# The prompt's compressed attention units: where the mask, the scaling and the first exponential are done

### What does this kernel compute?

```python
def _masked_softmax(s, mask):
    s = jnp.where(mask, s.astype(jnp.float32), NEG)
    m = jnp.max(s, axis=-1, keepdims=True)
    e = jnp.where(mask, jnp.exp(s - m), 0.0)
    return e / jnp.maximum(jnp.sum(e, axis=-1, keepdims=True), 1e-30)
...
    s = jnp.einsum('btgrd,bngd->btgrn', q, comp[:, :, 0]) * scale
    p = _masked_softmax(s, (cend[None, :] <= qpos[:, None])[None, :, None, None, :])
    o_c = jnp.einsum('btgrn,bngd->btgrd', p.astype(q.dtype), comp[:, :, 1])
...
    o = g[..., 0:1] * o_c + g[..., 1:2] * o_s + g[..., 2:3] * o_w
```

### What does the change do?

For a compressed unit TensorE first writes the mask (now in bf16) into the banks of the scores, as identity times mask, one matmul per bank; the scores accumulate onto it. VectorE takes the maximum straight from PSUM and subtracts it in two instructions that also bring the scores to SBUF. TensorE turns the exponentials as they are, without the factor gate over sum. VectorE computes the factor as before and multiplies it into the values, four instructions that write `nsa`, in place of ScalarE's two copies. ScalarE's copies of key 3 come after the first exponential instead of ahead of it.

```diff
@@ -122,7 +122,7 @@
         new_mask = own("new_mask", [TS, 2, TS], BF16)
         causal = own("causal", [P, P], BF16)
         ident_b = own("ident_b", [P, P], BF16)
-        cmp_mask = own("cmp_mask", [P, NT, PC])
+        cmp_mask = own("cmp_mask", [P, NT, PC], BF16)
         cmp_any = own("cmp_any", [P, NT])
         NVEC = 3 * KC + KC + KC
         PER = 2 * 2 * QT
@@ -461,7 +461,6 @@
         heads_weighed = sem("heads_weighed")
         heads_added = sem("heads_added")
         cmp_added = sem("cmp_added")
-        cmp_made = sem("cmp_made")
         pcomp_v_zero = sem("pcomp_v_zero")
         scores = sem("scores")
         peaks = sem("peaks")
@@ -1205,6 +1204,10 @@
                 if n >= 2:
                     pe.wait_ge(probs_made, n - 1)
                 if kind == "cmp":
+                    for h in range(2):
+                        pe.matmul(ps[:, b + h, 0:R // 2 * NT * PCW].rearrange("p (m t n) -> p m t n", t=NT, n=PCW)[:, :, :, 0:PC],
+                                  ident_b[:], cmp_mask[:].unsqueeze(1).to_broadcast([P, R // 2, NT, PC]),
+                                  start=True, stop=False, skip_group_check=True)
                     for mm in range(R // 2):
                         for tt in range(NT):
                             for h in range(2):
@@ -1212,7 +1215,8 @@
                                 parts = slice(h * d, (h + 1) * d)
                                 last = pe.matmul(ps[:, b + h, at0:at0 + PC],
                                                  qT[parts, g * (R // 2) + mm, tt * P:(tt + 1) * P],
-                                                 pcomp_k[parts, g * PC:(g + 1) * PC], start=True, stop=True)
+                                                 pcomp_k[parts, g * PC:(g + 1) * PC], start=False, stop=True,
+                                                 skip_group_check=True)
                 else:
                     for h in range(2):
                         parts = slice(h * d, (h + 1) * d)
@@ -1226,10 +1230,7 @@
             def turn_probs(n):
 
                 kind, g, m, t, s = units[n]
-                if kind == "cmp":
-                    pe.wait_ge(cmp_made, cmp_upto[n])
-                else:
-                    pe.wait_ge(probs_made, n + 1)
+                pe.wait_ge(probs_made, n + 1)
                 if n >= 1:
                     pe.wait_ge(probs_out[0], n)
                     pe.wait_ge(probs_out[1], full_upto[n - 1])
@@ -1690,8 +1691,6 @@
             act.wait_ge(job_out[1], count[1])
             act.activation(gates[:, 0:NT], kv[:, 0:NT, 2 * KV:], ACT.Sigmoid)
             act.activation(gates[0:NS, NT], kv[0:NS, NT, 2 * KV:], ACT.Sigmoid).then_inc(gates_made, 1)
-            copy_keys(act, act.copy, 3)
-
             for n in range(NU + 4):
                 if 2 <= n < NU + 2 and units[n - 2][0] == "full":
                     t = units[n - 2][3]
@@ -1713,16 +1712,12 @@
                                                   accum_out=total[:, m, t, s, h:h + 1])
                     last.then_inc(probs_made, 1)
                 if n == 0:
+                    copy_keys(act, act.copy, 3)
                     copy_keys(act, act.copy, 4)
                 if 3 <= n < NU + 3:
                     kind, g, m, t, s = units[n - 3]
                     done = full_upto[n - 3] // 2 + 2 * cmp_upto[n - 3]
-                    if kind == "cmp":
-                        for half in range(2):
-                            act.wait_ge(values, done - 1 + half)
-                            act.copy(nsa[:, 2 * half:2 * half + 2, g * R * d:(g + 1) * R * d],
-                                     ps[:, 6 + half, :].rearrange("p (t c) -> p t c", t=2)).then_inc(cmp_added, 1)
-                    elif s == 1:
+                    if s == 1:
                         act.wait_ge(values, done)
                         act.copy(heads_t[(full_upto[n - 3] // 2 - 1) % 2][:].rearrange("p s q -> p (s q)"), ps[:, 6, 0:2 * P])\
                            .then_inc(heads_out, 1)
@@ -2133,21 +2128,21 @@
                     b = n % 2 * 2
                     if kind == "cmp":
                         every = probs[n % 2][:, 0].rearrange("p (a n) -> p a n", n=PCW)
-                        rows = every[:, :, 0:PC]
                         if n >= 2:
                             dve.wait_ge(probs_turned, n - 1)
                         dve.memset(every[:, :, PC:PCW], 0.0)
                         dve.wait_ge(scores, n + 1)
+                        own_step.done(dve.tensor_reduce(
+                            cshift[:].rearrange("p (h a) -> p h a", h=2),
+                            ps[:, b:b + 2, 0:R // 2 * NT * PCW].rearrange("p h (a n) -> p h a n", n=PCW)[:, :, :, 0:PC], AX, ALU.max))
                         for h in range(2):
                             by_head = every.rearrange("p (t h) n -> p h t n", h=R)
+                            most = cshift[:, h * R // 2 * NT:(h + 1) * R // 2 * NT].rearrange("p (m t) -> p m t", t=NT)
                             last = dve.tensor_tensor(
                                 by_head[:, h:R:2, :, 0:PC],
                                 ps[:, b + h, 0:R // 2 * NT * PCW].rearrange("p (m t n) -> p m t n", t=NT, n=PCW)[:, :, :, 0:PC],
-                                cmp_mask[:].unsqueeze(1).to_broadcast([P, R // 2, NT, PC]), ALU.add)
-                        own_step.done(last)
-                        own_step.done(dve.tensor_reduce(cshift[:], rows, AX, ALU.max))
-                        dve.tensor_tensor(rows, rows, cshift[:].unsqueeze(2).to_broadcast([P, NT * R, PC]), ALU.subtract)\
-                           .then_inc(peaks, 1)
+                                most.unsqueeze(3).to_broadcast([P, R // 2, NT, PC]), ALU.subtract)
+                        last.then_inc(peaks, 1)
                     else:
                         dve.wait_ge(scores, n + 1)
                         dve.tensor_reduce(peak[n % 2][:], ps[:, b:b + 2, 0:(t + 1) * P], AX, ALU.max, negate=True)\
@@ -2178,8 +2173,6 @@
                     gate = gates[:, 0:NT, 3 * R * g:3 * R * (g + 1)].rearrange("p t (h a) -> p t h a", a=3)[:, :, :, 0]
                     own_step.done(dve.tensor_tensor(cshare[:].rearrange("p (t h) -> p t h", h=R),
                                                     cshare[:].rearrange("p (t h) -> p t h", h=R), gate, ALU.mult))
-                    dve.tensor_tensor(rows, rows, cshare[:].unsqueeze(2).to_broadcast([P, NT * R, PC]), ALU.mult)\
-                       .then_inc(cmp_made, 1)
                 if n == 2:
                     copy_keys(dve, dve.tensor_copy, 5)
                 if n >= 4 and n - 4 < NU and units[n - 4][4] == 1:
@@ -2191,6 +2184,18 @@
                                       ps[:, 7, 0:2 * P].rearrange("p (h s c) -> p h s c", h=2, c=d),
                                       share[j % 2][:].rearrange("p s h -> p h s").unsqueeze(3).to_broadcast([P, 2, 2, d]),
                                       ALU.mult).then_inc(heads_weighed, 1)
+                if n >= 3 and n - 3 < NU and units[n - 3][0] == "cmp":
+                    g = units[n - 3][1]
+                    done = full_upto[n - 3] // 2 + 2 * cmp_upto[n - 3]
+                    for half in range(2):
+                        dve.wait_ge(values, done - 1 + half)
+                        for tt in range(2):
+                            a0 = (2 * half + tt) * R
+                            last = dve.tensor_tensor(
+                                nsa[:, 2 * half + tt, g * R * d:(g + 1) * R * d].rearrange("p (h c) -> p h c", c=d),
+                                ps[:, 6 + half, tt * R * d:(tt + 1) * R * d].rearrange("p (h c) -> p h c", c=d),
+                                cshare[:, a0:a0 + R].unsqueeze(2).to_broadcast([P, R, d]), ALU.mult)
+                        last.then_inc(cmp_added, 1)
 
             for c in range(2):
                 dve.wait_ge(gate_turned, c + 1)
```

### Where does the old version spend its time?

One profiled execution on the slowest core, in us unless ns is written; L12 is line 12 of the kernel. 1 busy time (PEld: TensorE's weight loads), 2 busy tenths in 40 slices (PEclk: granted clock), 3 DMA queues, 4 the chain that ended last, 5 costly groups with the idle time before them and its releaser, 6 DMA issues.

```text
span 703.5 us, 13573 instructions
## 1 busy us (share of the span) xinstructions
PE 662.7 (94%) x5517; PEld 468.0 (67%) x5517; DVE 376.7 (54%) x701; ACT 239.7 (34%) x649; POOL 151.6 (22%) x297
## 2 busy tenths in 40 slices
PE   2999999999999999998998999979899999999996
PEld 1898797999767786655655555556676666664442
DVE  2887876688523511324666676664555544324443
ACT  1021143223200001013675766724333333773211
POOL 7721222100004440000054543421112111000000
PEclk9999999999999999999899999999999999999998
DMA  9999996540014223003540013551766868511121
GB/s 224 313 386 349 377 398 237 188 170 1 1 28 128 61 90 99 1 1 104 235 185 2 1 46 137 181 198 51 269 208 224 289 221 282 187 51 54 60 95 55
DMA packets 39874, 108.79 MB, mean 155 GB/s; under 512 B 6556, under 2 KB 19915, under 8 KB 39717
## 3 DMA queue, kind: packets, MB, share of 16 engines
q1 hardware_dynamic: 29352, 56.87, 23.4%
q0 software_dynamic: 9280, 50.34, 20.5%
q10 hardware_dynamic: 1181, 0.72, 0.4%
HBM read 102.58 MB, written 11.59 MB: 162 GB/s over the span
## 4 chain that ended last, share of the span: by engine, by line
PE 88%; DVE 6%; ACT 3%; issue 1%; DMA 1%; POOL 0%; POOLq 0%; ACTq 0%; DVEq 0%
PE ps L1000 19%; PE ps L1193 9%; PE ps L1493 8%; PE ps L1158 8%; PE ps L1330 5%; PE ps L1219 4%; PE ps L1267 4%; PE ps L1243 4%; PE ps L1411 3%; PE ps L1395 3%; PE ps L1343 2%; DVE top L2253 2%; PE ps L1356 2%; PE ps L948 2%; PE ps L1222 1%
## 5 line engine op out<-in xcount | busy, mean ns | idle before, releaser
L1000 PE MATMUL ps<-xd,w 128*128 128x192 f32 (+1 forms) x512 | 94.9, 329 | 0.1
L1000 PEld LDWEIGHTS ps<-xd,w 128*128 128x128 f32 x512 | 85.5, 192 | 1.7 <-DVE xd L1902 1.5
L1894 DVE STREAM_TRANSPOSE xt<-cache 128x768 f32<-128x768 f32 x64 | 62.2, 973 | 27.7 <-PE ps L1000 26.1
L1193 PE MATMUL ps<-wcols,hT 128*128 128x384 f32 (+1 forms) x192 | 65.4, 497 | 0.0
L1330 PE MATMUL ps<-zw,hT 128*128 128x256 f32 x256 | 63.5, 388 | 1.6 <-ACT z_gate L1748 0.9
L1902 DVE TENSOR_TENSOR xd<-xt 128x768 f32<-128x768 f32 x64 | 58.7, 917 | 2.7 <-PE ps L1000 2.7
L2153 DVE TENSOR_REDUCE peak<-ps 128x2 f32<-128x1024 f32 (+3 forms) x48 | 39.4, 822 | 33.9 <-PE ps L1222 33.8
L1493 PE MATMUL ps<-w_o,mixT 128*128 128x512 f32 x128 | 55.8, 594 | 0.0
L1000 PE MATMUL ps<-xt,w_both 128*128 128x192 f32 x256 | 54.9, 338 | 0.5 <-DVE xt L1894 0.5
L1711 ACT ACTIVATE probs<-ps,peak 128x512 f32<-128x512 f32 (+3 forms) x96 | 49.8, 525 | 16.1 <-DVE peak L2153 15.2
L1193 PEld LDWEIGHTS ps<-wcols,hT 128*128 128x128 f32 x192 | 36.0, 190 | 25.5 <-issue 9.5
(11 more groups left out here) (360 smaller groups left out, 1045.2 us busy)
## 6 DMA issues: line engine op xcount, KB each, us to landing
wcols<-in_w_ada SPq DMA_DIRECT2D x6, 2048.0 KB, 12.0
win_rows<-in_state_win_kv SPq DMA_DIRECT2D x8, 768.0 KB
out<-in_state_win_kv SPq DMA_DIRECT2D x1, 6048.0 KB
zw<-in_w_in SPq DMA_DIRECT2D x4, 1024.0 KB, 6.5
wcols<-in_w_in SPq DMA_DIRECT2D x2, 1536.0 KB, 9.9
w_o<-in_w_out SPq DMA_DIRECT2D x1, 3072.0 KB, 10.6
w<-in_phi_w SPq DMA_DIRECT2D x16, 128.0 KB, 5.2
x_rows<-in_x_prompt SPq DMA_DIRECT2D x1, 2048.0 KB, 16.9
```

What stands on the lines that cost most here:

```text
L1000: last = pe.matmul(out, w[:, k, :], x[:, k * G:(k + 1) * G, 0:width], start=(s == 0 and k == 0), stop=(s == JP - 1), skip_group_check=True)
L1193: last = pe.matmul(ps[:, job_bank[j], 0:width], hT[:, c, t * P:(t + 1) * P], w[:, c, col:col + width], **flags)
L1894: dve.transpose(xt[n % NXT][:].rearrange("p x e (s c) -> p (e s) x c", c=32), rows).then_inc(rows_turned, 1)
```

### How fast was the old version?

| what | before |
|---|---|
| time, median of 3 (lowest, highest) | 706.38 us (705.92, 706.53) |
| the profiled execution: time, span | 705.21 us, 703.5 us |
| TensorE matmuls, busy | 662.7 us, 94% |
| TensorE weight loads, busy | 468.0 us, 67% |
| VectorE, busy | 376.7 us, 54% |
| ScalarE, busy | 239.7 us, 34% |
| GpSimd, busy | 151.6 us, 22% |
| TensorE's share of the chain that ended last | 88% |
| 326 to 345 us (1st compressed unit): PE, DVE, ACT busy | 16.26, 11.78, 11.22 of 19 us |
| 368 to 390 us (2nd compressed unit): PE, DVE, ACT busy | 19.45, 14.64, 12.32 of 22 us |
| 390 to 414 us (full units alone): PE, DVE, ACT busy | 23.87, 15.41, 17.12 of 24 us |
| TensorE waiting for VectorE's scaled probabilities (L2181) | 3.2 us in 3 waits |

### What did the forecast say?

VectorE's queue was taken to bound the few microseconds around a compressed unit. Second and third units gain 3.8 us together, the first 0.2: 706.4 - 4.0 = 702.4 us, range 700.9 to 704.6.

### Faster or slower?

The edit saved 0.9% of the run time.

The changed kernel took 698.70 us (median of 4, 697.72 to 702.76), the kernel before 706.15 us (median of 4, 705.36 to 706.53): 7.45 us less, a ratio of 0.991 with a 95% interval from 0.9884 to 0.9937. It is faster, by nearly twice the 4.0 us that were forecast.

A forecast was written before the change was run, and what follows sets the result against it.

The forecast's parts named there:

- Turning the probabilities unscaled: Second and third compressed units: TensorE's 2.2 us wait for VectorE's scaling goes; with the mask's move, 1.9 us gained in each.
- its next limit: Second compressed unit: the following turn needs VectorE's copy of the unit, ending near 380.6, so it starts near 380.9, not 382.85.
- The mask on TensorE: Compressed units: two subtractions of about 0.4 us replace two mask additions, the 0.68 subtraction goes; mask matmuls give back about 0.25.
- The four multiplications cost nothing: After the values in compressed units: they replace ScalarE's copies where VectorE stood idle before its next peak, so no cost.
- The way to the other side: VectorE's multiplications, 1.7 us, delay its next peak in three units: 5.1 lost against 4.0 gained, 707.8 us; chance of slower 0.06.
- The first unit, 0.2 us: First compressed unit: the first exponential comes earlier, but the same scores wait for key 3's copies; gain 0 to 0.8, say 0.2.
- The gain reaches the end: After the compressed units: TensorE carries the rest of the chain, so the 4.0 us should reach the kernel's end.

### Why was the prediction right in size for two units and too small for the first?

The main cause of the measured 7.45 us: the attention became 7.03 us shorter, taken in three stretches, each from the first matmul of one compressed unit to that of the next (the third to the last transposing of the heads). The second and third stretch gave 3.7 us, which was forecast, and the first gave 3.3, where 0.2 was forecast. The first unit's 3.3 us comes from moving two copies of ScalarE, those of key 3, behind the first exponential. With these copies put back alone the kernel took 701.93 us instead of 698.70, and the first stretch 43.18 us instead of 39.71. With this move alone made in the kernel before, the kernel took 703.63 us, a ratio of 0.996 (0.9941 to 0.9979), and the first stretch 40.11 us instead of 43.03.

- **Turning the probabilities unscaled, right in size, its next limit not shown.** The forecast was that TensorE no longer waits for VectorE's scaling and that the next turn (the transposing of the next unit's probabilities) is then held by VectorE's copy of the compressed unit; with the mask's move it came to 1.9 us in each of two units. Measured: the next turn came 2.0 us sooner after the unit's first matmul (11.1 for 13.1 us), and the stretches became 1.94 and 1.77 us shorter. With the unscaled turn alone in the kernel before they became 1.46 and 1.53 us shorter, and the kernel took 701.16 us. The copy ended at 11.0 us, about where it was forecast, but TensorE's own matmuls ahead of the turn ended there too, and the chain that ended last went through VectorE's next peak, ScalarE's exponentials and its copy of the heads. So it is in part luck that the turn came when the forecast, which counted the copy alone, had it.
- **The mask on TensorE, about right.** Two matmuls were priced at 0.25 us and took 0.22 on the chain. Adding this part to the unscaled turn shortened the two stretches by another 0.5 and 0.4 us.
- **The four multiplications cost nothing, right.** They took 1.62 us in each unit, after the values, and nothing of TensorE waited for them. The way to the other side, that they hold up VectorE's next peak in three units, did not come true. Its sum had a slip: 706.4 with 5.1 lost and 4.0 gained is 707.5 us and not 707.8.
- **The first unit, 0.2 us: this step failed, it measured 3.3.** The argument was that the first exponential comes earlier but the next scores then wait for the copies instead. They did wait for the copies, 0.79 us for 2.48. Two things were missed. One is ScalarE's load of the exponential's table, 1.28 us, which stood in the trace of the kernel before at 331.58 us. Behind the copies it lay between them and the exponential; with nothing but waits between the sigmoids and the exponential it ran at once, 2.45 us before the exponential started. In all the next scores started 1.37 us sooner after the unit's first matmul (5.55 for 6.92). In the kernel before, loading the table early with the copies left in place made it 1.28. The other is TensorE's clock: after its 2.48 us of waiting the granted clock was 0.50 for some 7 us; after the change it stayed at 1.00. With the same wait filled with 16 transposes that nobody reads the clock stayed at 1.00 too, the scores started no sooner, and the stretch was still 1.63 us shorter: that is what the fall cost. The kernel's time does not resolve so little (705.31 us against 706.28, ratio 0.9972 to 1.0015). 1.37 and 1.63 are 3.0 of the 3.3; the rest was not taken apart.
- **The gain reaches the end, right on the whole.** The medians kept 7.45 us. The first profiled execution showed only 2.5 us of span, as it began the attention 1.2 us later and then lost 3.3 us in the sample stage, which follows the attention and where the clock fell to means of 0.92 and 0.91 over two stretches of 20 us.

On the table load the Trainium skill, "ScalarE: Activation LUTs", section "What ACT_TABLE_LOAD costs", states about 1283 ns for the load and about 2.66 us for a whole switch with its drain. The load's 1.28 us agree with every trace here; taking the switch off the chain was worth 1.28 us, not 2.66, and in the kernel before the exponential began 0.01 us after the load ended.

On the clock, the Trainium skill, "TensorE: Matmul & The Clock Gate", section "What's actually happening", says that "the default state is throttled, and activity releases the throttle" and names half and full rate as the two states. The traces agree on the two rates: around the first unit, microseconds that lie wholly inside the fall show 0.50, all others outside its edges 1.00.

Open: what exactly decides the fall and its length. In the kernel before with the copies moved, TensorE waited 1.49 and then 0.53 us and the clock stayed at 1.00; with the table loaded early it waited 1.19 and then 0.48 us and the clock fell. With the probabilities turned unscaled and nothing else changed it waited the same 2.48 us, but the fall was about half as long and the first stretch took 41.29 us; so the 3.3 us hold for a fall as long as that of the kernel before.

Open too is whether the falls in the sample stage belong to the change. The one trace of the kernel before has none from 480 to 520 us; the trace of after and the six of the experiments have one or more, among them those of the kernel before with nothing but the 16 transposes or the early load added. Other executions of the kernel before ran at a lower mean clock than its trace: 0.988 in the slowest of twenty (709.37 us), 0.993 in the trace (705.21 us), 0.995 in the fastest (703.35 us). So in some executions it spends more time at the lower rate than its trace shows, though where is not on record. Nor is the clock shown to be the whole of these differences: one execution of the kernel before took 707.51 us at 0.995, and with the two copies put back one step of the sample stage took 20.01 us at a granted clock of 1.00, against 18.81 in the kernel before.

### What carries over to other kernels?

Look for a table load between the last work of ScalarE that is early and the first that is awaited: an unrelated copy in between can keep 1.28 us of loading on the path, and moving the copy behind the exponential takes it off. Where TensorE stands still on the chain, read the granted clock of the next ten microseconds before pricing the wait: here a wait of 2.48 us cost another 1.63 in slow matmuls. When an operand's scaling can move behind the matmul, the price to check is not the multiplication, which found idle time, but what the engine's next release then waits for.

### What did the hardware show that was not expected?

A fall of the clock over some 7 us at half rate cost 1.63 us of the stretch and not half its length. A shorter wait did not always prevent the fall (1.19 and 0.48 us with it, 1.49 and 0.53 us without). And the same code behind the attention took 238.45 to 241.78 us from one trace to the next, with clock falls of different length in it.
